# Layer 0 attention: output scaling moved to VectorE, sums of squares to GpSimd, sums of exponentials in a ring of 4

## The edit

In layer 0 the two ScalarE instructions per query tile (the square with its sum, and the scaled copy into Y) are gone. VectorE makes the scaled copy, for tile i-1 behind the second `biased` of step i, and for the last tile of a unit directly behind that. GpSimd, once a unit, squares the unit's eight tiles (128x8x128), folds the product in seven additions to eight sums and goes on with the two operations that it had before. The sums of exponentials and their reciprocals have four places for each map in place of two, and `combine` no longer waits for an earlier scaled copy.

```diff
-        YJ = at("YJ", [P, P], F32, oHL + 12 * KB)
+        YQ = at("YQ", [P, NT, P], F32, oHL + 12 * KB)
...
-        DEN = small("DEN", 4)
-        RDN = small("RDN", 4)
+        DEN = small("DEN", 8)
+        RDN = small("RDN", 8)
...
                         if L == 0:
+
                             g = 16 * it + 8 * b
+                            pool.wait_ge(o_ok[0][0], 2 + g + NT)
+                            pool.wait_ge(stack_lo, n + 1)
+                            pool.sem_inc(waited, 1)
+                            ys = Y[:, :, bass.ds((2 * it + b) * P, P)]
+                            nc.gpsimd.tensor_tensor(YQ[:], ys, ys, ALU.mult).then_inc(y_sq, 1)
+                            for k, w in enumerate((64, 32, 16, 8, 4, 2)):
+                                pool.wait_ge(y_sq, g + k + 1)
+                                nc.gpsimd.tensor_tensor(YQ[:, :, 0:w], YQ[:, :, 0:w], YQ[:, :, w:2 * w], ALU.add).then_inc(y_sq, 1)
+                            pool.wait_ge(y_sq, g + 7)
+                            pool.sem_inc(waited, 1)
+                            sums = YSS[:, bass.ds(g, NT)].rearrange("p (t o) -> p t o", o=1)
+                            nc.gpsimd.tensor_tensor(sums, YQ[:, :, 0:1], YQ[:, :, 1:2], ALU.add).then_inc(y_sq, 1)
                             sums = YSS[:, bass.ds(g, NT)]
                             pool.wait_ge(y_sq, g + NT)
-                            pool.wait_ge(stack_lo, n + 1)
+                            pool.sem_inc(waited, 1)
                             nc.gpsimd.tensor_tensor(sums, sums, EPSP[:], ALU.add).then_inc(y_ms, 1)
...
                     nc.scalar.activation(pr, pr, ACT.Exp, bias=NMX[:, c:c + 1], scale=-1.0,
-                                         accum_out=DEN[:, c:c + 1]).then_inc(s_ex[m][L], 1)
+                                         accum_out=DEN[:, m + 2 * (t % 4):m + 2 * (t % 4) + 1]).then_inc(s_ex[m][L], 1)
...
-                        def scaled(i):
-
-                            act.wait_ge(o_pe[0][0], g + i + 1)
-                            c = 2 * (i % 2)
-                            act.wait_ge(o_ok[0][0], g + i + 2)
-                            nc.scalar.activation(YJ[:], weighed(0, 0, i), ACT.Square, scale=RDN[:, c:c + 1],
-                                                 accum_out=YSS[:, bass.ds(g + i, 1)]).then_inc(y_sq, 1)
-                            copy(Y[:, i, bass.ds((2 * it + b) * P, P)], weighed(0, 0, i), scale=RDN[:, c:c + 1]).then_inc(o_ok[0][0], 1)
-
                         for i in range(NT):
                             if L == 0:
                                 if i == NT - 2:
                                     next_stack(2, 3)
                                 expo(0, g, i + 1)
-                                if i > 0:
-                                    scaled(i - 1)
                                 expo(1, g, i + 1)
                                 turned(0, i)
-                                if i == NT - 1:
-                                    scaled(i)
...
                         def combine(i):
-                            c0 = 2 * (i % 2)
+                            c0 = 2 * (i % 4)
                             dve.wait_ge(s_ex[0][0], g + i + 1)
                             dve.wait_ge(s_ex[1][0], g + i + 1)
-                            dve.wait_ge(o_ok[0][0], g + i + 1)
...
+                        def scaled_both(i):
+
+                            dve.wait_ge(o_pe[0][0], g + i + 1)
+                            v.tensor_scalar(Y[:, i, bass.ds(u * P, P)], weighed(0, 0, i), RDN[:, 2 * (i % 4):2 * (i % 4) + 1], None,
+                                            ALU.mult).then_inc(o_ok[0][0], 1)
+
...
                                 combine(i)
                                 biased(1, b, g, i + 1)
+                                if i > 0:
+                                    scaled_both(i - 1)
+                                if i == NT - 1:
+                                    scaled_both(i)
```

More of the change, by code:

```diff
@@ L1565, in combine @@
                                                    in1=PR[0][i % 2][:, ks], op0=ALU.mult, op1=ALU.add).then_inc(c_ok, 1)
+                        def scaled_both(i):
+                            dve.wait_ge(o_pe[0][0], g + i + 1)
+                            v.tensor_scalar(Y[:, i, bass.ds(u * P, P)], weighed(0, 0, i), RDN[:, 2 * (i % 4):2 * (i % 4) + 1], None,
+                                            ALU.mult).then_inc(o_ok[0][0], 1)
                         def scaled(m, i):
-                            c = m + 2 * (i % 2)
+                            c = m + 2 * (i % 4)
                             dve.wait_ge(s_ex[m][1], g + i + 1)
```

## The computation

```python
def block(i):                                   # 128 queries
    s = jnp.einsum('bqmhd,bkmhd->bmhqk', qb, k) * scale
    s = s - slopes[:, None, None] * dist
    s = jnp.where(dist >= 0, s, -jnp.inf)
    p = jax.nn.softmax(s, axis=-1)
    a = p[:, 0] - lam * p[:, 1]
    return jnp.einsum('bhqk,bkhd->bqhd', a, v)
...
ya = rmsnorm(ya, ev_subln_gain[i]) * (1.0 - lambda_init)
x = x + jnp.concatenate([ya, yb], axis=-1) @ ev_w_out[i]
```

## The kernel as it stood

| what | value |
|---|---|
| median of three runs | 2434.33 us |
| profiled execution, its own time | 2435.21 us |
| span of the trace | 2433.4 us |
| layer 0 attention, four units | about 228 to 356 us of the span |
| unit from 260 to 291 us: busy PE / DVE / ACT / POOL | 23.79 / 22.86 / 26.74 / 12.71 us |
| unit from 291 to 323 us: busy PE / DVE / ACT / POOL | 23.92 / 23.73 / 27.61 / 12.97 us |
| chain of waits from 225 to 372 us: squares (YJ, L1125) / scaled copies (Y, L955) | 4.5% / 3.2% |

### One profiled run, no edit

The page is one execution under the profiler, slowest core; times in us unless marked ns, Lnnn a source line. Parts: engine busy times, 40 slices in busy tenths (PEclk is TensorE's granted clock), DMA queues, the critical chain, the costliest instruction groups (busy, mean ns, idle before and its releaser), DMA issues.

```text
span 2433.4 us, 30792 instructions
## 1 busy us (share of the span) xinstructions
PE 2279.0 (94%) x10656; PEld 1882.0 (77%) x10656; DVE 1326.9 (55%) x2034; ACT 798.9 (33%) x1373; POOL 509.9 (21%) x372
## 2 busy tenths in 40 slices
PE   7998779779999999999899998999689999999998
PEld 6876658668888888887788877878568888888886
DVE  4335766755555555555412236666745555555554
ACT  4125871422222222222311136651532222222221
POOL 0022430332222222221100032210432222222220
PEclk9999999989999999999999998999899999999999
DMA  4011111011111111111111111111011111111112
GB/s 167 18 65 43 30 47 37 22 48 52 56 53 52 56 52 52 52 53 70 35 35 52 44 52 35 35 35 52 13 48 53 52 52 52 52 52 52 52 52 96
DMA packets 138336, 123.15 MB, mean 51 GB/s; under 512 B 6160, under 2 KB 113168, under 8 KB 138256
## 3 DMA queue, kind: packets, MB, share of 16 engines
q1 hardware_dynamic: 137968, 122.05, 16.4%
q10 hardware_dynamic: 288, 0.05, 0.0%
HBM read 107.40 MB, written 4.19 MB: 46 GB/s over the span
## 4 chain that ended last, share of the span: by engine, by line
PE 67%; issue 22%; ACT 5%; DVE 4%; POOL 2%; DMA 0%; DVEq 0%; POOLq 0%; ACTq 0%; SPq 0%
PE PS L896 12%; PE PS L898 12%; PE PS L897 12%; PE PS L617 9%; PE PS L618 9%; PE PS L619 9%; PE PS L705 3%; POOL QRS L579 1%; ACT PR L1098 1%; PE PS L689 1%; DVE X L1395 1%; ACT PT L955 1%; ACT JUNK L961 1%; PE PS L671 1%; PE PS L672 1%
## 5 line engine op out<-in xcount | busy, mean ns | idle before, releaser
L1324 DVE TENSOR_TENSOR SLOTl<-SLOT,RING 128x512 fp32r<-128x512 f32 x308 | 213.2, 695 | 161.4 <-ACT RING L955 161.4
L541 POOL TENSOR_TENSOR SLOT<-SLOT,SLOT 128x512 f32<-128x512 f32 x176 | 240.7, 1367 | 145.5 <-PE PS L898 104.6
L617 PE MATMUL PS<-WDh,HIDh 128*128 128x512 f32 x640 | 249.0, 389 | 0.0
L618 PE MATMUL PS<-WDl,HIDh 128*128 128x512 f32 x640 | 249.0, 389 | 0.0
L619 PE MATMUL PS<-WDh,HIDl 128*128 128x512 f32 x640 | 249.0, 389 | 0.0
L1733 DVE TENSOR_TENSOR X<-PS,X 128x512 f32<-128x512 f32 x320 | 212.6, 681 | 33.2 <-PE PS L619 33.2
L548 POOL TENSOR_TENSOR P<-U,P 128x512 f32<-128x512 f32 x44 | 56.7, 1288 | 821.3 <-DVE U L1703 821.3
L955 ACT ACTIVATE RING<-SLOT 128x512 fp32r<-128x512 f32 x308 | 183.8, 623 | 98.8 <-POOL SLOT L541 68.5
L896 PE MATMUL PS<-B1h,RING 128*128 128x512 f32 x352 | 142.1, 404 | 23.9 <-DVE SLOTl L1324 17.5
L705 PE MATMUL PS<-V,PT 128*128 x864 | 117.2, 282 | 26.6 <-ACT PT L955 23.4
L898 PE MATMUL PS<-B1h,SLOTl 128*128 128x512 f32 x352 | 141.4, 402 | 0.0
(11 more groups left out here) (251 smaller groups left out, 5378.8 us busy)
## 6 DMA issues: line engine op xcount, KB each, us to landing
SLOT<-in_ffn_w_gate SPq DMA_DIRECT2D x88, 256.0 KB, 2.9
SLOT<-in_ffn_w_up SPq DMA_DIRECT2D x88, 256.0 KB, 2.8
WDs<-in_ffn_w_down SPq DMA_DIRECT2D x40, 512.0 KB, 3.5
K<-K SPq DMA_DIRECT2D x32, 256.0 KB, 4.4
RG<-in_od_w_in SPq DMA_DIRECT2D x12, 512.0 KB, 3.8
RQ<-in_ev_w_in SPq DMA_DIRECT2D x8, 512.0 KB, 3.7
RD<-in_ev_w_out SPq DMA_DIRECT2D x4, 1024.0 KB, 5.0
RQ<-in_od_w_in SPq DMA_DIRECT2D x8, 512.0 KB, 3.8
```

Source lines behind the costliest of these rows:

```text
L541: nc.gpsimd.tensor_tensor(at_w[dst], at_w[x], at_w[y], op).then_inc(w_sum, 1)
L617: pe.matmul(dst, lh, rh, start=first, stop=False)
L618: pe.matmul(dst, lh, rl, start=False, stop=False)
L1324: return v.tensor_tensor(dst, src, hi.bitcast(F32), ALU.subtract)
```

## Forecast, written ahead of the run

ScalarE was busiest, but its exponentials wait for VectorE, whose stream nearly fills the steps. Unit ends 4.5, steps 1 and layer's end 1 make 6.5 us slower, from 2434.3 to about 2441; predicted 2440.5 us, range 2431 to 2447.

## On the chip

Slower: a run takes 0.66% more time than it did.

The changed kernel takes 2451.04 us, the median of four runs (2447.59 to 2453.06), where the kernel before takes 2434.36 us: a ratio of 1.0066, 95% interval 1.0049 to 1.0084, so about 16.7 us slower.

What follows compares the result with a forecast made beforehand.

Steps and rivals of the forecast that it cites:

- The price of a scaled copy on VectorE: Each scaled copy was estimated to cost VectorE 0.36 us, 2.9 us a unit.
- Inside a unit: Within a unit's steps, the copy fills VectorE idle time that vanishes anyway; balance zero to 0.5 us lost.
- The unit ends: At three inner unit ends, the last scaled copy delays the next biased 1.5 us, about 4.5 us in all.
- GpSimd was priced as a stream beside the others: On GpSimd, squares and foldings take about 7.3 us, 9.3 with the power; next keys' low parts move some 3 us later.
- The layer's end: After the last weigh: factors at 364 us, not 356.8; multiplication 3 us later, output weights 2.5 us sooner; 1 us lost.
- The strongest way to the other side: Early turns save 2.5 us a unit and take up the unit-end wait: about 2430 us; no separate chance given.

## Review

### Why the prediction failed on the size

The measured cause first: the square and the additions that the change puts on GpSimd cost 13.7 of the 16.7 us. With them left out the kernel took 2437.37 us, with them 2451.04. The rest is the balance of two effects, both measured without the sums: the order of the last scaled copy on VectorE costs 8.6 us (2437.37 us with it, 2428.75 us with that copy one step later), and taking the work off ScalarE gains 5.7 us (2428.75 us against 2434.46 before). The prediction had the sign right (slower), but gave 2440.5 us and a range up to 2447, and the time was 2451.04.

Two names are used below. A unit is one head of layer 0, eight steps for eight query tiles; in each step VectorE joins the two softmax maps (the combine), and its two passes that add the bias and find the row extremes are the biased. A unit end is the time from the combine of the last tile to the second combine of the next unit.

- *The price of a scaled copy on VectorE.* Said: 0.36 us. Measured: a median of 0.346 us.
- *Inside a unit, zero to 0.5 us lost.* With the sums left out and the last copy one step later, the way from the second combine of a unit to its eighth took 21.7 to 22.0 us in the three later units, where the kernel before has 21.8: this held. In the changed kernel it took 0.8 to 1.1 us longer. There single combines that met the next keys' low parts on GpSimd took 1.48 and 1.51 us in place of 0.75, which the prediction did not count.
- *The unit ends, 1.5 us each because the last copy waits on VectorE ahead of the next unit's work.* With the sums left out the unit ends were 1.6, 3.6 and 1.6 us longer than before; with the copy also moved one step later they were as before (9.2 us). So the mechanism was right, and the size at two of three; at the middle one TensorE's granted clock was 0.58 from 284 to 288 us, ahead of that unit's last weigh (the multiplication with the values), which may be the rest of it; that was not tried by itself. But in the changed kernel the unit ends lost 2.7, 3.4 and 4.4 us, and moving the copy alone gained nothing there (2450.15 us): the instructions that came sooner met GpSimd's in another place.
- *The step that failed: GpSimd was priced as a stream beside the others, 9.3 us with a cost of 1 us at the layer's end.* The length was right (9.2 to 9.4 us from the square to the power in the inner units); what it does to VectorE was missing. A combine on VectorE takes both operands from SBUF, and so do the square, the additions and the low parts on GpSimd: in these traces one waits for the other. A combine of 128 columns took 1.53 us and ended 0.15 us behind the square; beside GpSimd fills of 7.0 us, which read nothing, the same combine took 0.35 us, and the attention 3.9 us less. The Trainium skill, page "SBUF — State Buffer", section "SBUF: two separate sides", says that VectorE and GpSimd share a pair of ports under an exclusive lock, which a VectorE instruction with two SBUF inputs needs when GpSimd reads SBUF, and that the loser blocks for the whole instruction; by that rule, the trace agrees, with the 1.53 against 0.35 us, and with the biased, whose second operand is in PSUM, at 0.41 us beside the additions.
- *The layer's end, 1 us lost.* Measured 6.1 us (12.7 to 18.8, from the end of the last weigh to the first addition to X). The chain there: the last scaled copy, the square, the additions, the power, the multiplication of the attention output Y with the norm factors, which VectorE runs behind the low part of the output weights. The prediction had the factors about 10 us behind the last weigh and the multiplication 3 us later, and took most of that off again because ScalarE starts the output weights sooner. That subtraction fails: the multiplication starts at the later of the two, so weights that are ready sooner gain nothing while it waits for the factors. With fills in place of the sums the multiplication started 10.1 us behind the last weigh (6.8 before), and the layer's end took 3.3 us longer than before. In the changed kernel GpSimd's reads also met VectorE's low parts: the sums took 9.8 us in place of 7.0 to 7.1, the factors came 12.8 us behind the last weigh (2.8 before), and the low part of the output weights ended 8.0 us behind it (6.9 before), while the multiplication waited 4.84 us for the factors. With the sums left out in the last unit alone the kernel took 2441.24 us, 8.8 us less than the changed kernel when each is set against the kernel before as measured beside it (7.9 and 16.7 us above it), and the layer's end 11.1 us, which is 1.6 us less than before: the saving that was counted on exists, and the sums hid it.
- *The strongest way to the other side, about 2430 us if earlier turns shorten the units.* (A turn is TensorE's transposing of the combined weights.) The condition did not come true: even with the sums left out and the last copy one step later the steps were no shorter than before (21.7 to 22.0 us against 21.8). That kernel took 2428.75 us, 5.7 less than before; its trace is 1.4 us shorter than the one before between the last combine and the last weigh's end, and 2.0 us in the layer's end, where ScalarE no longer stands in the way. So freeing ScalarE was worth about 5.7 us, and the sums and the order together took nearly four times as much (22.3 us).

How the 13.7 us split, by the traces: 6.1 us in the attention (138.2 against 132.1) and 7.7 us in the layer's end (18.8 against 11.1). Of the 6.1, 3.9 went away when GpSimd was as long busy without reading; 2.2 stayed, with the keys' low parts late and colliding. The 3.9 is a net figure, as low parts hit combines harder in that run (they lengthened one in each later unit by 1.4, 1.2 and 2.0 us, against 0.7, 0.4 and 0.8). Of the 7.7, 2.8 went away in the same run (18.8 to 16.0), which is the collision with VectorE's low parts; 4.9 are the length of the chain alone. TensorE's granted clock was 0.50 for some 4 us behind the first unit end; with extra matmuls that kept it at 1.0 there the kernel took 2452.44 us, though they were in the way themselves. The ring of four sums of exponentials was not tried by itself.

### What to carry to other kernels

When work moves to GpSimd, look at what VectorE runs at that moment: here a combine with both inputs in SBUF ended only 0.14 to 0.15 us behind GpSimd's reading instruction (1.53 us in place of 0.35), so a cheap side job stretched the one instruction that everyone waited for. A reduction that was done tile by tile as a by-product, and is then done once at the end of a unit, puts its whole chain behind the last tile; ask what waits for it in the last unit, where nothing is left to hide it. Where an instruction waits for two things, a saving on the one that comes first is no saving. And an in-order copy that waits for the last result of a unit belongs behind the first instructions of the next: here that was worth 8.6 us, though only where the sums on GpSimd were gone.

### What the runs showed of the hardware

- Two engines that exclude each other hurt both ways: six additions of GpSimd took 4.56 to 4.70 us in the inner units and 6.41 us beside VectorE's low parts, of which two went from 2.36 to 4.06 us.
- A GpSimd fill did not take part in this: seven fills of 128x1024 in 7.01 us left the combine beside them at 0.35 us.
- On GpSimd a square of 128x1024 took 1.89 us in the inner units, but the last steps on eight elements took 0.20 us each with 0.17 to 0.26 us between them, and the power of 128x8 took 1.64 us: the chain of ten instructions took 9.2 to 9.4 us.
